# Earlier starts and later scan outputs in a two-block kernel: convolution accumulators, gate products, folds, pointwise products, output products

### What is the reference?

```python
mx = silu(c) @ w_ada + b_ada                      # six vectors of 1024, of which sh1, sc1 modulate first
px = modulate(rmsnorm(x, g_norm1), sh1, sc1) @ w_in
qk = silu(grid_conv(px[..., OFF_QK:OFF_V], w_conv))     # 3x3 depthwise, then SiLU
# scan over chunks, forward and backward; per chunk and direction:
s = einsum('bhjd,bhsd->bhjs', qc, kc) * exp(logw - m)
num = einsum('bhjs,bhsd->bhjd', s, vc) + dec * einsum('bhjk,bhkv->bhjv', qc, c0)
hc = num / maximum(abs(den), exp(-m))             # the step's output
c_new = dn * c0 + einsum('bhs,bhsk,bhsv->bhkv', wa, kc, vc)   # the cell
fu = fft2(u, axes=(1, 3)).real                    # folded to even and odd halves first
# second block
h = silu(layer_norm(causal_depthwise_conv(a * sigmoid(g), w_dw)))   # then h @ w_pw, the pointwise step
h = concatenate([y_a, y_b, y_c, y_d, y_e]) * silu(gate)             # "gated"
out = h @ w_out
```

### What does the change do?

1. Two convolution accumulators (`cacc`) alternate between tiles.
2. The turn of the last row group and its evacuation stand behind the first half of the modulation; the gate products are done in two halves of the reduction, each waiting for its half of the modulated inputs.
3. In the scan, VectorE makes the second direction's outputs of a step behind the next step's scores, and both cells stand together behind the first direction's outputs.
4. The folds of the first two groups stand ahead of the last modulation part, and the first half of the products on them ahead of the last row sums. The folded halves are laid out in the other order in the same buffer, so that the first two need one half of it.
5. In the second block the first pointwise product goes from behind gated piece 9 to ahead of piece 12, a weight split starts one piece earlier, and the output products wait for single gated pieces and not for all.

```diff
+    cacc = [t.cacc[:, :], t.memory[:, :, :, :].rearrange("p a b n -> p (a b n)")]
...
-    UE, UO = (t.FT[:, 2 * n:2 * n + 2, :].rearrange("p a (b n) -> p (a b) n", b=2) for n in range(2))
+    UE, UO = (t.FT[:, :, 512 * n:512 * n + 512] for n in range(2))
...
-        turn_group(2)
         pe.wait_ge(*at("columns", 0))
         for u in range(4):
+            if u == 2:
+                turn_group(2)
...
-        pe.wait_ge(*at("xm_ctx", KD - 1))
-        pe.wait_ge(*at("xm_ac"))
-        pe.wait_ge(*at("xm_ve"))
-        for c, cols in SPANS:
-            b, free = take(("gate_parts", c), ("gate_parts", c))
-            pe.wait_ge(*free)
-            for n in range(2):
+        for n in range(2):
+            pe.wait_ge(*at("xm_ctx", 4 * n + 3))
+            pe.wait_ge(*at("xm_ac", (2, 5)[n]))
+            pe.wait_ge(*at("xm_ve", 4 * n + 3))
+            for c, cols in SPANS:
+                if n == 0:
+                    b, free = take(("gate_parts", c), ("gate_parts", c))
+                    pe.wait_ge(*free)
+                b = bank_of[("gate_parts", c)]
                 for g in range(4):
-                    k = 2 * g + n
+                    k = 4 * n + g
...
-        pe.wait_ge(*at("ada_part", 15))
-        for n in range(2):
-            b, free = take(("ga2", n), ("ga2", n))
...
         for pair in range(2):
+            if pair:
+                pe.wait_ge(*at("ada_part", 15))
+                for n in range(2):
+                    b, free = take(("ga2", n), ("ga2", n))
...
             pe.wait_ge(*at("folded", 2 * pair + 1))
...
-            if c == 14:
-                pointwise_step(1)
+            if c in (12, 14):
+                pointwise_step((c - 12) // 2)
             b2_product(n, t2, half, ("gsilu", tile, half))
...
-            elif c == 9:
-                pointwise_step(0)
...
                 if j0 == 0:
                     pe.wait_ge(*at("b2_lo", N_COLS + n))
-                    pe.wait_ge(*at("gl"))
+                if n == 0:
+                    pe.wait_ge(*at("gl", 2 * len(GATED) - 4 + j0 // 4))
                 for jj, bank in enumerate(taken):
                     for k in range(k0, k1):
+                        if jj == 0 and k == GATED[-1][2]:
+                            pe.wait_ge(*at("gl", 2 * len(GATED) - 2 + j0 // 4))
...
         def convolve(tile):
-            o = t.cacc[:, :].rearrange("p (r w) -> p r w", w=GRID_W)
+            o = cacc[tile % 2].rearrange("p (r w) -> p r w", w=GRID_W)
             ve.wait_ge(*at("pads", tile, 768))
-            if tile:
-                ve.wait_ge(*at("qk_silu", tile - 1))
+            if tile > 1:
+                ve.wait_ge(*at("qk_silu", tile - 2))
...
+            if s > 2:
+                scan_output(s - 1, 1)
             if s == STEPS - 1:
                 for k in range(KD):
                     ve.wait_ge(*at("w_hi", "o", k))
                     ve.tensor_tensor(t.WOL[:, k, :], as_cols(t.wslot[2])[:, k, :], t.WOH[:, k, :].bitcast(F32), ALU.subtract).then_inc(*up("w_lo", "o", k))
+            if outputs:
+                scan_output(s, 0)
+            if s == STEPS - 1:
+                scan_output(s, 1)
+                continue
             for d in range(2):
-                ... the outputs of (s, d), then the cell of (s, d)
+                add_to_cell(s, d)
...
-        for n in range(5, 16):
+        for n in range(5, 15):
             ada_part(n)
-        ve.memset(UO[:, :, 0:1], 0.0)
-        for gi in range(NH):
+        ve.memset(UO[:, 0:2, 0:1], 0.0)
+        for gi in range(2):
+            fold(gi)
+        ada_part(15)
+        ve.memset(UO[:, 2:4, 0:1], 0.0)
+        for gi in (2, 3):
             fold(gi)
...
-            if c % 4 == 2:
+            if c % 4 == 1:
                 split_b2(n + 1)
```

More of the change, by code:

```diff
@@ L675, in tensor_program @@
         pe.wait_ge(*at("wg_pad"))
-        pe.wait_ge(*at("xm_ctx", KD - 1))
-        pe.wait_ge(*at("xm_ac"))
-        pe.wait_ge(*at("xm_ve"))
-        for c, cols in SPANS:
-            b, free = take(("gate_parts", c), ("gate_parts", c))
-            pe.wait_ge(*free)
-            for n in range(2):
+        for n in range(2):
[7 more added lines that the diff above has]
+                b = bank_of[("gate_parts", c)]
                 for g in range(4):
-                    k = 2 * g + n
+                    k = 4 * n + g
                     mm = pe.matmul(psum[b][32 * g:32 * g + 32, 0:cols], t.wg[:, k, :], t.XT[:, k, c:c + cols], start=n == 0, stop=n == 1, tile_position=(0, 32 * g))
-            mm.then_inc(*up("gate_parts_filled", c))
+                if n == 1:
+                    mm.then_inc(*up("gate_parts_filled", c))
         for tile in range(8):
@@ L846, in tensor_program @@
         mm.then_inc(*up("mod2_filled"))
-        pe.wait_ge(*at("ada_part", 15))
-        for n in range(2):
-            b, free = take(("ga2", n), ("ga2", n))
-            pe.wait_ge(*free)
-            mm = pe.matmul(psum[b][:, :], t.ones[:, :], kw[n].rearrange("p h j -> p (h j)"), start=True, stop=True)
-            mm.then_inc(*up("ga2_filled", n))
         pe.wait_ge(*at("dft"))
         for pair in range(2):
+            if pair:
+                pe.wait_ge(*at("ada_part", 15))
+                for n in range(2):
+                    b, free = take(("ga2", n), ("ga2", n))
+                    pe.wait_ge(*free)
+                    mm = pe.matmul(psum[b][:, :], t.ones[:, :], kw[n].rearrange("p h j -> p (h j)"), start=True, stop=True)
+                    mm.then_inc(*up("ga2_filled", n))
             pe.wait_ge(*at("folded", 2 * pair + 1))
@@ L1360, in silu_keys @@
             if tile >= 4:
-                ac.activation(t.KT[:, h, NCTX:TA], t.cacc[:, :], ACT.Silu)
+                ac.activation(t.KT[:, h, NCTX:TA], cacc[tile % 2], ACT.Silu)
                 ac.activation(t.KT[:, h, 0:NCTX], t.cacc2[:, :], ACT.Silu).then_inc(*up("qk_silu", tile))
             else:
-                ac.activation(t.QT[:, h, :], t.cacc[:, :], ACT.Silu).then_inc(*up("qk_silu", tile))
+                ac.activation(t.QT[:, h, :], cacc[tile % 2], ACT.Silu).then_inc(*up("qk_silu", tile))
         def split_v():
@@ L1796, in scalar_program @@
             ac.copy(t.GH[:, tile, halves(half)], tm[m]).then_inc(*up("gh", c))
-            if c % 4 == 1:
+            if c % 4 == 0:
                 split_b2(n + 1)
@@ L1858, in vector_program @@
             ve.tensor_copy(dst[:, :], filled("params", i)[:, 0:n]).then_inc(*up("columns", i))
-        evacuate_group(2)
-        ve.wait_ge(*at("xt_ac"))
-        ve.wait_ge(*at("xt_ve"))
         ve.wait_ge(*at("columns", 3))
@@ L1876, in vector_program @@
             settle(ve.scalar_tensor_tensor(scale, scale, 1.0, of_both(0), ALU.add, ALU.mult), "mod1", half)
+            if half == 0:
+                evacuate_group(2)
+                ve.wait_ge(*at("xt_ac"))
+                ve.wait_ge(*at("xt_ve"))
             for k in range(KD)[ks]:
@@ L1915, in convolve @@
                     if n == 0:
+                        if tile > 4:
+                            ve.wait_ge(*at("qk_silu", tile - 1))
                         ins = ve.tensor_scalar(t.cacc2[:, :], src, wc, None, ALU.mult)
@@ L1980, in vector_program @@
         settle(ve.memset(t.CS[:, :, :, :], 0.0), "cell_zero")
+        def scan_output(s, d):
+            a_, b_ = psum[4 * d + 2], psum[4 * d + 3]
+            c = chunk_at(s, d)
+            ve.wait_ge(*at("num", s, d, 1))
+            raw = all_banks[:, 4 * d + 2:4 * d + 4, 0:258].rearrange("p b (h j) -> p b h j", h=2)[:, :, :, DH]
+            em_col = t.COL[:, c, 24 + 4 * d:28 + 4 * d].rearrange("p (b h) -> p b h", b=2)
+            dn = t.den[d][:, :, :].rearrange("p (b h) a -> p b (h a)", b=2)
+            settle(ve.tensor_tensor(dn, raw, em_col, ALU.max), "den", s, d, 0)
+            settle(ve.scalar_tensor_tensor(dn, raw, -1.0, dn, ALU.mult, ALU.max), "den", s, d, 1)
+            settle(ve.reciprocal(t.den[d][:, :, :], t.den[d][:, :, :]), "den", s, d, 2)
+            if s > 2:
+                ve.wait_ge(*at("h", s - 1, 1 - d) if d == 0 else at("h", s, 0))
+            for h in range(NH):
+                o = t.H[:, c - 2, blocks(h)]
+                num = (a_ if h < 2 else b_)[:, (h % 2) * 129:(h % 2) * 129 + DH]
+                if s < 2 + TT // 2:
+                    ins = ve.tensor_scalar(o, num, t.den[d][:, h, :], None, ALU.mult)
+                else:
+                    ins = ve.scalar_tensor_tensor(o, num, t.den[d][:, h, :], o, ALU.mult, ALU.add)
+            ins.then_inc(*up("h", s, d))
+        def add_to_cell(s, d):
+            s_, t_ = psum[4 * d], psum[4 * d + 1]
+            ve.wait_ge(*at("added", s, d))
+            ve.wait_ge(*at("end", s, d))
+            if s >= 2:
+                ve.wait_ge(*at("num", s, d, 1))
+            for h in range(NH):
+                o = t.CS[:, d, h, :]
+                u = (t_ if h < 2 else s_)[:, (h % 2) * 129:(h % 2) * 129 + 129]
```

(9 more changed lines are left out.)

### What did one profiled run look like?

How to read it: one execution, slowest core, us unless ns; L and a number is a source line. 1 busy time by engine, 2 the same in 40 slices (tenths; PEclk the granted TensorE clock), 3 DMA queues, 4 the chain that set the end, 5 groups by cost and what they waited for, 6 DMA issues and landing times.

```text
span 1942.6 us, 21983 instructions
## 1 busy us (share of the span) xinstructions
PE 1840.6 (95%) x8840; PEld 1503.8 (77%) x8840; DVE 1296.1 (67%) x1546; ACT 861.8 (44%) x1120; POOL 218.6 (11%) x107
## 2 busy tenths in 40 slices
PE   6989899999999999579999999999999999999998
PEld 4678798878888888468888878888867888866787
DVE  3798687873222253578898998989972657974245
ACT  5522243122111133637887878878743124234210
POOL 0100151000000000002133320312200000300003
PEclk8999999999999999889999999999999999999999
DMA  8210234630111142649999999999942110110502
GB/s 302 77 48 0 73 104 133 200 115 33 54 44 53 45 175 96 272 169 344 398 390 394 393 380 398 386 398 398 369 182 66 44 41 25 44 44 22 195 23 87
DMA packets 109096, 340.67 MB, mean 175 GB/s; under 512 B 9602, under 2 KB 54631, under 8 KB 84419
## 3 DMA queue, kind: packets, MB, share of 16 engines
q1 hardware_dynamic: 98434, 312.97, 42.4%
q0 software_dynamic: 4464, 16.25, 3.1%
q10 hardware_dynamic: 6096, 10.05, 1.4%
HBM read 314.31 MB, written 24.68 MB: 175 GB/s over the span
## 4 chain that ended last, share of the span: by engine, by line
PE 69%; DVE 19%; ACT 4%; DMA 4%; issue 3%; SPq 0%; DVEq 0%; ACTq 0%
PE banks L1032 6%; PE banks L1034 6%; PE banks L1033 6%; PE banks L1093 4%; PE banks L1094 4%; PE banks L1095 4%; DVE conv_acc L1908 4%; DVE expert_w_lo L2233 3%; PE banks L797 3%; PE banks L796 3%; PE banks L798 3%; DMA wslot<-in_experts 2%; PE banks L1252 2%; PE banks L1253 2%; DMA FT<-in_w_ada 2%
## 5 line engine op out<-in xcount | busy, mean ns | idle before, releaser
L2233 DVE TENSOR_TENSOR expert_w_lo<-wslot,expert_w_hi 128x2048 fp32r<-128x2048 f32 x192 | 431.3, 2288 | 16.7 <-ACT expert_w_hi L1571 16.6
L1571 ACT CAST expert_w_hi<-wslot 128x2048 fp32r<-128x2048 f32 x192 | 358.1, 1913 | 41.3 <-DMA wslot<-in_experts 41.0
L1032 PE MATMUL banks<-expert_w_hi,expert_xT_hi 128*128 128x512 f32 x512 | 201.7, 394 | 3.1 <-DVE expert_xT_lo L2238 3.1
L1034 PE MATMUL banks<-expert_w_hi,expert_xT_lo 128*128 128x512 f32 x512 | 200.2, 391 | 0.0
L1033 PE MATMUL banks<-expert_w_lo,expert_xT_hi 128*128 128x512 f32 x512 | 199.8, 390 | 0.0
L1093 PE MATMUL banks<-XFT_hi,block_w_hi 128*128 128x512 f32 x416 | 170.2, 409 | 5.0 <-DVE block_w_lo L2248 3.7
L1094 PE MATMUL banks<-XFT_lo,block_w_hi 128*128 128x512 f32 x416 | 165.3, 397 | 0.0
L1095 PE MATMUL banks<-XFT_hi,block_w_lo 128*128 128x512 f32 x416 | 165.3, 397 | 0.0
L2576 POOL DMA_INDIRECT x_rows<-expert_y,token_of_slot x15 | 103.6, 6906 | 245.4 <-DVE expert_y L2284 245.4
L796 PE MATMUL banks<-XT_hi,bslot_part 128*128 128x512 f32 x320 | 124.8, 390 | 0.0
L798 PE MATMUL banks<-XT_hi,bslot_part 128*128 128x512 f32 x320 | 124.5, 389 | 0.0
(11 more groups left out here) (475 smaller groups left out, 3743.7 us busy)
## 6 DMA issues: line engine op xcount, KB each, us to landing
wslot<-in_experts SPq DMA_DIRECT2D x192, 1024.0 KB, 10.2
FT<-in_w_ada SPq DMA_DIRECT2D x16, 1024.0 KB, 5.2
wslot<-in_w_in SPq DMA_DIRECT2D x14, 1024.0 KB, 5.0
wslot<-in_w_ada SPq DMA_DIRECT2D x3, 2048.0 KB, 15.6
ld<-ld_rows SPq DMA_DIRECT2D x20, 256.0 KB, 3.5
x_rows<-in_x SPq DMA_DIRECT2D x8, 512.0 KB, 8.0
wslot<-in_qk_tiles SPq DMA_DIRECT2D x8, 512.0 KB, 3.5
bslot<-in_branch_f SPq DMA_DIRECT2D x8, 512.0 KB, 3.5
```

The lines of the kernel that those rows point to most:

```text
L1032: pe.matmul(bank[:, :], x_hi[:, kk, :], t.e_hi[r][:, k, :], start=kk == 0, stop=False)
L1034: mm = pe.matmul(bank[:, :], x_lo[:, kk, :], t.e_hi[r][:, k, :], start=False, stop=kk == KD - 1)
L1571: ac.copy(t.e_hi[r][:, :, :], e_raw[r]).then_inc(*up("e_hi", n))
L2233: ve.tensor_tensor(t.e_lo[r][:, :, :], e_raw[r], t.e_hi[r][:, :, :].bitcast(F32), ALU.subtract).then_inc(*up("e_lo", n))
```

### How long did it take before?

| | us |
|---|---|
| median of the runs | 1941.81 |
| profiled execution, its own time | 1943.88 |
| profiled execution, span | 1942.6 |
| TensorE busy | 1840.6 (95%) |
| VectorE busy | 1296.1 (67%) |
| ScalarE busy | 861.8 (44%) |
| GpSimd busy | 218.6 (11%) |
| mean granted TensorE clock | 0.979 of full |

### Did it help?

Faster: a run takes 0.94% less time than it did.

| | before | after |
|---|---|---|
| median of the runs, us | 1942.38 (4 runs) | 1924.17 (4 runs) |
| lowest and highest, us | 1939.12, 1943.32 | 1918.82, 1926.99 |
| ratio after to before | | 0.9906, 95% interval 0.9878 to 0.9934 |
| profiled execution, its own time, us | 1943.88 | 1918.82 |
| profiled execution, span, us | 1942.6 | 1917.5 |

The kernel became 18.2 us faster by the medians. The two profiled executions differ by more, 25.1 us between their spans, because the one of before took 1943.88 us, more than any of its four runs, and the one of after is the fastest of its four. So the traces serve here to read stages, and the medians to read sizes. Between the two profiled executions TensorE's idle time (span less busy time) fell from 102.0 to 84.4 us and its busy time by 7.5 us, with 8,840 matmuls in both.

A forecast was written before the change was run, and what follows sets the result against it. The prediction took TensorE to bound most of the kernel, with gains where it waits for VectorE or ScalarE: 3 + 4.5 + 1 + 2.5 + 5 = 16 us, less 2 us, giving 1928 us, range 1919 to 1937 us.

The forecast's parts named there:

- Convolutions: Between convolution tiles: at least four SiLUs of 1.06 us leave VectorE's chain, and TensorE's 4.5 us idle before the scan goes.
- Scan: Scan steps: 2.5 us of TensorE's 4.9 us cell waits regained, less about 1.5 us in the last step: 1 us.
- Modulation and gates: Front: half of the gate products' 5.90 us runs during the modulation's second half, about 3 us; moved turn counted as nothing.
- Folds: At the folds: TensorE's 2.7 us wait for the last modulation part is filled with products, 2.5 us.
- Second block: Second block: waits of 3.0 us for the pointwise input and 2.9 us for the last gated piece mostly go, 5 us.
- The discount of 2 us for new small waits: Whole kernel: 2 us taken off the summed gain of 16 us for new small waits.
- The forecast's way to a slower time: Scan: delayed outputs make VectorE the limit, eight steps grow about 1.5 us each, clock drops: 1948 us; slower, chance 0.05.

### Why the time fell, and why the forecast was nearly right

The main cause: TensorE sets the time, and the change took away waits in which it stood idle, at five places, together with a stretch of low clock behind several of them. In the two profiled executions, whose spans differ by 25.1 us, TensorE's idle time fell by 17.6 us, and the same 8,840 matmuls kept it busy 7.5 us less. The five parts put into the kernel one at a time gained 8.1 us (second block), 4.9 us (convolution accumulators), 2.5 us (scan order), 1.9 us (modulation and gates) and 1.7 us (folds). The intervals of the first three exclude no change; those of the last two don't. The sum is 19.1 us, against 18.2 us for all together. With intervals of 2 to 3 us to either side of each part this does not show that no part hides another, and in the traces two of them do not add up: the third scan step began 6.7 to 7.7 us earlier with the accumulators alone, 3.7 to 4.6 us earlier with the modulation and gates alone, and 8.2 to 9.1 us earlier with all.

The forecast was 1928 us, between 1919 and 1937, and 1924.17 us came. That it came so near is in part luck: three of its five terms were too small, by 5.0 us together, two too large, by 1.9 us, and the clock that came back stood in none of them.

- **Convolutions, forecast 4.5 us: 4.9 us.** The step was that a SiLU of about 1 us between two tiles leaves VectorE's chain, four times at least, and TensorE's idle time of 4.5 us before the scan takes it up. It held: four idle times of VectorE went, 1.10 to 1.50 us each, and with the second accumulator alone TensorE's idle time fell to 0.9 us. A part was not foreseen: behind the idle time the granted clock had been 0.70 over 10 us, with the second accumulator it was 1.00, and the first two scan steps took 18.07 instead of 20.76 us. So in the trace the part is worth 6.7 to 7.7 us, in the medians 3.1 to 7.0.
- **Scan, forecast 1 us: 2.5 us.** The mechanism was right in both directions and the first term too small. I gave 2.5 us to the steps and took 1.5 us off for the last one. A step went from 8.87 to 8.39 us, about 3.4 us over seven such steps, and the last one gave 1.6 us back (in the changed kernel the delayed outputs began at 292.71 us, and the split of the output weights behind them at 294.35). That makes 1.8 us; in the traces the stretch from the third step to the Fourier inputs shrank by 2.6 to 2.8 us, and where the rest comes from was not followed up. The median's interval, 0.6 to 4.5 us, would hold the forecast's 1 us too. VectorE, which I had named nearly a second limit, was busy 18.55 of 20 us in the steady part with the new order alone, and TensorE 20.00: there was room for all of TensorE's gaps.
- **Modulation and gates, forecast 3 us: not confirmed.** Alone, the part gained 1.9 us with an interval from a loss of 1.9 to a gain of 3.5 us, which holds nothing as well as 3 us. In the traces the first query product began 4.1 us earlier with the part alone and 2.4 us with the whole change. The step that did not come out is that half of the gate products' 5.90 us would leave the chain. In the changed kernel the second half stands behind 4.18 us of idle TensorE and took 4.49 us at a granted clock of 0.50, where the first half took 2.36 us; so 1.4 us left there, and another 1.0 us because the second half began earlier. And the moved turn, which I had counted as nothing, let TensorE wait 2.2 to 2.6 us for the modulation weights, whose transfers began at 13.91 us in one of these two traces and at 15.00 us in the other.
- **Folds, forecast 2.5 us: 1.7 us**, within the scatter of the stretch. In place of the wait of 2.7 us came two of 1.0 to 1.1 us, so little of it went as waiting; the step that it would be filled with products failed for most of it. The clock, 0.80 to 0.86 before and 1.00 with the folds moved alone, gave the rest in the traces.
- **Second block, forecast 5 us: 8.1 us.** By the medians this is the term that missed by most, though the interval, 4.9 to 11.1 us, just holds 5; in the traces the stretch from the scaling of the gating values to the end became 6.2 to 8.9 us shorter. I counted the waits of 3.0 and 2.9 us, and left out the one of 3.7 us for split weights, which the split one piece earlier takes away. I also did not see the new wait of 4.2 us for the finished convolution's means. Nor did I count the clock: with the output products' waits loosened alone, the kernel took 115.85 us from the first output product to the end instead of 117.5. That move alone gained 2.7 us, between 0.6 and 5.6; how the rest is shared between the later pointwise product and the earlier split was not run.
- **The discount of 2 us for new small waits** had no row behind it. New waits did come, 4.2, 2.2 and 0.7 us, but the parts run alone already contain theirs, and the discount took the forecast gain from 16 to 14 us, further from the measured 18.2.
- **The forecast's way to a slower time**, in which TensorE's numerators wait about 1.5 us for the delayed outputs in each of eight scan steps, hardly appeared: one wait of 0.7 us and one of 0.2 us in the whole scan.

### What carries over to other kernels?

When TensorE sets the time, an idle stretch of it can cost more than its length: here, behind the same 3.0 us of idle time, the same eight products took 3.70 us in two kernels and 5.15 to 5.40 us in four. So look at the granted clock of the 10 us behind each wait, and count what comes back. A product that is moved behind a longer idle stretch can give back part of the gain in the same way, as the second half of the gate products did (4.49 us behind 4.18 us of idle time, 2.36 us for the first half). When several small moves are made at once, cut both traces at the same few instructions and time the parts alone: a stage that nobody touched varied by nearly 6 us here, more than four of the five parts gained.

### What did the runs show of the hardware?

The same wait cost a different clock in different executions. Six of the eight kernels have the wait of 3.0 us ahead of the first pointwise product. The same eight products behind it took 3.70 us in the kernel before and with the scan's order alone, and 5.15 to 5.40 us in the kernels with the modulation and gates, the accumulators, the folds or the output products' waits alone. Two of the six, first with the accumulators alone and then with the scan's order alone (start us, us, engine, line, operation; in brackets idle us before it and what ended that):

```profile
1747.33 5.25 PE L1225 MATMUL banks<-arena,ga2b 128*128 128x512 f32 x8 [2.99 <-ACT arena L1774]
```

```profile
1747.62 3.70 PE L1223 MATMUL banks<-arena,ga2b 128*128 128x512 f32 x8 [2.99 <-ACT arena L1772]
```

The Trainium skill's page "TensorE: Matmul & The Clock Gate", in its part on the HAM clock gate, says that the clock has two levels, 1.2 and 2.4 GHz, that activity releases the upper one, and that at a kernel's start the number of slow matmuls is not the same in each run. The traces agree with the two levels where a stretch lies wholly in one: the second half of the gate products ran at a granted clock of 0.50, that is 1.2 GHz. And they show a like spread in the middle of a kernel, with 3.70 or 5.25 us behind one idle time.
